# The first two projections of a streaming encoder layer, interleaved block by block

**Profile.** How to read it: one execution, slowest core, us unless ns; L and a number is a source line. 1 busy time by engine, 2 the same in 40 slices (tenths; PEclk the granted TensorE clock), 3 DMA queues, 4 the chain that set the end, 5 groups by cost and what they waited for, 6 DMA issues and landing times.

```text
span 2244.9 us, 37278 instructions
## 1 busy us (share of the span) xinstructions
PE 2160.8 (96%) x14230; PEld 2130.5 (95%) x14230; DVE 1524.6 (68%) x1578; ACT 667.2 (30%) x850; POOL 1144.8 (51%) x783
## 2 busy tenths in 40 slices
PE   7999999999999999999999998989999999898998
PEld 6999999999999999999999998979999999898988
DVE  6576767165757667676757546477777578989866
ACT  4443434113223232323232212232222242433322
POOL 4556555342434334243434243458777768787660
PEclk9999999999999999999999998999999999999999
DMA  3212113431211111121212124423434564433312
GB/s 123 67 58 67 57 57 103 148 95 43 76 55 52 60 47 60 47 64 43 67 45 74 37 84 131 129 80 123 153 128 144 181 199 166 148 105 126 113 61 81
DMA packets 88577, 207.53 MB, mean 92 GB/s; under 512 B 8848, under 2 KB 14096, under 8 KB 87472
## 3 DMA queue, kind: packets, MB, share of 16 engines
q1 hardware_dynamic: 62960, 132.58, 19.2%
q10 hardware_dynamic: 25536, 73.83, 9.7%
HBM read 157.03 MB, written 49.34 MB: 92 GB/s over the span
## 4 chain that ended last, share of the span: by engine, by line
PE 75%; DVE 13%; issue 5%; ACT 3%; DMA 2%; POOL 2%; DVEq 0%; SPq 0%; ACTq 0%; POOLq 0%
PE ps L809 42%; PE ps L1032 21%; PE ps L1131 3%; DVE vt L1709 2%; PE ps L930 2%; DVE acc L1712 2%; DVE form_lo L1712 2%; PE ps L958 1%; DVE tmp L1712 1%; PE ps L976 1%; PE ps L979 1%; DVE snap L1712 1%; ACT vt L1141 1%; DVE xm_lo L1712 1%; PE ps L984 1%
## 5 line engine op out<-in xcount | busy, mean ns | idle before, releaser
L687 POOL TENSOR_TENSOR w_hi<-w_raw,ones 128x512 fp32r<-128x512 f32 x218 | 264.9, 1215 | 837.3 <-PE ps L809 809.1
L809 PE MATMUL ps<-u_hi,w_hi 128*128 128x364 f32 x1560 | 348.1, 331 | 17.1 <-POOL w_lo L690 9.6
L690 POOL TENSOR_TENSOR w_lo<-w_raw,w_hi 128x512 fp32r<-128x512 f32 x218 | 348.3, 1598 | 17.1
L809 PE MATMUL ps<-u_hi,w_lo 128*128 128x364 f32 x1560 | 344.8, 329 | 0.0
L809 PE MATMUL ps<-u_lo,w_hi 128*128 128x364 f32 x1560 | 344.3, 329 | 0.0
L809 PEld LDWEIGHTS ps<-u_hi,w_hi 128*128 128x128 f32 x1560 | 271.0, 189 | 19.6 <-issue 10.6
L809 PEld LDWEIGHTS ps<-u_lo,w_hi 128*128 128x128 f32 x1560 | 271.7, 188 | 0.0
L809 PEld LDWEIGHTS ps<-u_hi,w_lo 128*128 128x128 f32 x1560 | 271.6, 188 | 0.0
L1032 PE MATMUL ps<-form_hi,hi 128*128 128x274 f32 x784 | 169.8, 299 | 27.2 <-DVE small L1712 17.0
L1032 PE MATMUL ps<-form_hi,w_hi 128*128 128x274 f32 x776 | 163.9, 292 | 6.9 <-DVE small L1712 6.5
L1032 PE MATMUL ps<-form_hi,lo 128*128 128x274 f32 x784 | 168.0, 297 | 0.0
(11 more groups left out here) (286 smaller groups left out, 4511.6 us busy)
## 6 DMA issues: line engine op xcount, KB each, us to landing
w_raw<-in_w SPq DMA_DIRECT2D x290, 256.0 KB, 2.6
stage<-hid_forms SPq DMA_DIRECT2D x42, 548.0 KB, 4.0
rstd<-in_w SPq DMA_DIRECT2D x42, 256.0 KB, 2.7
hid_forms<-acc ACTq DMA_DIRECT2D x12, 822.0 KB, 6.6
bc<-out_rows ACTq DMA_DIRECT2D x8, 1092.0 KB, 6.1
hid_forms<-stage ACTq DMA_DIRECT2D x6, 1096.0 KB, 4.4
hid_forms<-acc ACTq DMA_DIRECT2D x6, 1096.0 KB, 4.4
acc<-in_x_t SPq DMA_DIRECT2D x8, 546.0 KB, 8.3
```

The source lines that it names most:

```text
L687: nc.gpsimd.tensor_tensor(w_hi[:, c, :], w_raw[:, c, :], one, ALU.mult).then_inc(s_whi, 1)
L690: nc.gpsimd.tensor_tensor(w_lo[:, c, :], w_raw[:, c, :], w_hi[:, c, :].bitcast(F32), ALU.subtract).then_inc(s_wlo, 1)
L809: mm = nc.tensor.matmul(slots[slot][:, t, :], w, r(k)[:, t * TW:(t + 1) * TW], start=(k == 0 and n == 0), stop=(k == last_k and n == 2))
```

**Old kernel.**

| | before |
|---|---|
| time, median of 3 | 2244.81 us (2244.59 to 2246.16) |
| the profiled execution: time, span | 2246.67 us, 2244.9 us |
| TensorE busy | 2160.8 us (96%) |
| VectorE busy | 1524.6 us (68%) |
| ScalarE busy | 667.2 us (30%) |
| GpSimd busy | 1144.8 us (51%) |
| granted TensorE clock, mean | 0.986 |

**Computes.**

```python
u = rmsnorm(x, norm_mix)                    # x * rsqrt(mean(x*x) + EPS) * gain, D_MODEL = 1024
proj = u @ w_in
xr, gr, xm, zm, pi, pf, ga, gb = parts      # proj, cut along its columns
xr_c, conv_r_new = causal_conv(xr, conv_r, cw_r, cb_r)
h_seq, h_last = rglru(xr_c, h_r, wa, ba, wx, bx, lam)   # gates: block-diagonal products of xr_c
y_a = h_seq * gelu(gr)
mix = sigmoid(ga) * (y_a @ wpa) + sigmoid(gb) * (y_b @ wpb)
x = x + mix @ w_out
x = x + (relu(rmsnorm(x, norm_mlp) @ w_up) ** 2) @ w_down
```

**Patch.** In the first round XR and GR, which have a PSUM slot each, are multiplied in one interleaved order: XR 0, XR 1, GR 0, XR 2, GR 1, XR 3, GR 2, GR 3, XR 4 to 7, the norm's sum over partitions, GR 4, GR 5, the three broadcasts, GR 6, GR 7. The first two weight chunks are therefore the first halves of XR and GR, the next two their second halves; the loads (`sync`), the splits (`gpsimd`) and the counts that TensorE waits for follow that order. The first weight chunk is loaded ahead of everything, the second behind the first block of x. The split of the fourth chunk also waits until VectorE has done the sum of squares. `weight_block` is the old loop body of `product`, taken out as a function. Later rounds are as before.

```diff
     @block.sync
+        sp.dma_start(w_raw[:, 0, :], w_d[0]).then_inc(s_raw[0], 16)
         sp.dma_start(small[:], small_d).then_inc(s_small, 16)
         for j in range(KB):
             sp.dma_start(acc[:, j, :], x_t[j]).then_inc(s_x[j], 16)
-            if j < 2:
-                sp.dma_start(w_raw[:, j, :], w_d[j]).then_inc(s_raw[j], 16)
+            if j == 0:
+                sp.dma_start(w_raw[:, 1, :], w_d[2]).then_inc(s_raw[1], 16)
...
                 at = [5 * n + q for q in range(4)] + [4 * n + D_AO, 4 * n + (D_AO + 1)] + [5 * n + 4]
+                if isinstance(i, int) and n == 0:
+                    at[1], at[2] = at[2], at[1]
...
     @block.gpsimd
         split(0, 0, True)
         split(1, 0, True)
+        split(0, 1, False)
+        pool.wait_ge(s_ssum, KB - 1)
+        split(1, 1, False)
         def both(i):
-            split(0, i + 1, False)
-            split(1, i + 1, False)
-        loop(pool, W_MLP // 2 - 1, both)
+            split(0, i + 2, False)
+            split(1, i + 2, False)
+        loop(pool, W_MLP // 2 - 2, both)
...
     @block.tensor
+        def weight_block(slot, k, last_k, chunk, ws, off, last, rhs_hi, rhs_lo, before=None, done=None):
+            if chunk is not None:
+                pe.wait_ge(s_wlo, chunk + 1)
+            if before is not None:
+                before(k)
+            hi, lo = w_hi[:, ws, off:off + P], w_lo[:, ws, off:off + P]
+            for n, (w, r) in enumerate(((hi, rhs_hi), (hi, rhs_lo), (lo, rhs_hi))):
+                for t in range(TILES):
+                    mm = nc.tensor.matmul(slots[slot][:, t, :], w, r(k)[:, t * TW:(t + 1) * TW],
+                                          start=(k == 0 and n == 0), stop=(k == last_k and n == 2))
+            if last:
+                mm.then_inc(s_chunk, 1)
+            elif k == last_k and done is not None:
+                mm.then_inc(done, 1)
...
+        def first_xr(k):
+            pe.wait_ge(s_nlo, k + 1)
+            weight_block(RG_SLOT[0][XR], k, KB - 1, (0, 2)[k // 4] if k % 4 == 0 else None, 0, (k % 4) * P, k % 4 == 3,
+                         *U)
+
+        def first_gr(k):
+            weight_block(RG_SLOT[0][GR], k, KB - 1, (1, 3)[k // 4] if k % 4 == 0 else None, 1, (k % 4) * P, k % 4 == 3,
+                         *U)
+
+        def first_pair():
+            pe.wait_ge(*rg_free(XR, 0, 0))
+            pe.wait_ge(*rg_free(GR, 0, 0))
+            first_xr(0)
+            first_xr(1)
+            first_gr(0)
+            first_xr(2)
+            first_gr(1)
+            first_xr(3)
+            first_gr(2)
+            first_gr(3)
+            for k in range(4, KB):
+                first_xr(k)
+            first_norm()
+            first_gr(4)
+            first_gr(5)
+            for t in range(TILES):
+                broadcast(t)
+            first_gr(6)
+            first_gr(7)
+
         def rg(i, first=False):
...
-                pe.wait_ge(*rg_free(XR, i, half))
-                product(at[XR], pick(c), *U, before=(lambda k: pe.wait_ge(s_nlo, k + 1)) if start else None)
-                pe.wait_ge(*rg_free(GR, i, half))
                 if start:
-                    first_norm()
-                product(at[GR], pick(c + 2), *U,
-                        before=(lambda k: [broadcast(t) for t in range(TILES)] if k == 1 else None) if start else None)
+                    first_pair()
+                else:
+                    pe.wait_ge(*rg_free(XR, i, half))
+                    product(at[XR], pick(c), *U)
+                    pe.wait_ge(*rg_free(GR, i, half))
+                    product(at[GR], pick(c + 2), *U)
...
     # VectorE, the drain of XR
-            dve.wait_ge(s_chunk, W_RG + 7 * n + 2)
+            dve.wait_ge(s_chunk, W_RG + 7 * n + (3 if isinstance(n, int) and n == 0 else 2))
```

More of the change, by code:

```diff
@@ L796, in _ @@
     def _(pe):
+        def weight_block(slot, k, last_k, chunk, ws, off, last, rhs_hi, rhs_lo, before=None, done=None):
[12 more added lines that the diff above has]
+                mm.then_inc(done, 1)
         def product(slot, blocks, rhs_hi, rhs_lo, before=None, done=None):
-            last_k = len(blocks) - 1
             for k, (chunk, ws, off, last) in enumerate(blocks):
[L801 to L814, removed]
+                weight_block(slot, k, len(blocks) - 1, chunk, ws, off, last, rhs_hi, rhs_lo, before, done)
         def full(chunk):
```

**Estimate beforehand.** The prediction took VectorE, not TensorE, to bound the first 31 us; 6.0 us from four moved blocks plus 0.6 less 0.2 and 0.5 gave 5.9 us, hence 2238.9 us, range 2236.6 to 2241.8 us.

**After the run.** Change in run time: -0.2%.

| | before | after |
|---|---|---|
| time, median of 11 | 2244.81 us (2243.07 to 2249.76) | 2241.56 us (2238.18 to 2243.18) |
| ratio after / before | | 0.998, 95% interval 0.9972 to 0.9988 |
| the profiled execution: time, span | 2246.67 us, 2244.9 us | 2238.32 us, 2236.5 us |
| TensorE busy | 2160.8 us | 2158.7 us |
| granted TensorE clock, mean | 0.986 | 0.986 |

The change makes the kernel faster by 3.25 us between the medians, by about 4.5 us by the ratio, and by 2.7 to 6.3 us by its interval (0.12% and 0.28% of 2244.8 us).

The account below looks back on a forecast made before the run.

Parts of the forecast that it names:

- What bounds this stretch: First 31 us: VectorE busy all of 10 to 30 us; TensorE not the limit, waiting six times for u_lo, 6.3 us.
- Four blocks, 6.0 us: First round: four GR blocks of 1.5 us each move into TensorE's gaps, 6.0 us earlier.
- 0.6 us of the broadcast's wait: Ahead of the broadcasts: two GR blocks cover about 0.6 us in which TensorE stood idle for the broadcast's operand.
- The start, 0.5 us: First loads: x's second block comes behind one more 256 KB load, delaying VectorE's chain by perhaps 0.5 us.
- The third chunk, 0.2 us: Ahead of XR 4: its chunk is split about 1 us later; XR 4 to 7 end near 31.5 instead of 31.3 us.
- Convolution and WA: End of first round: WA starts near 54 us, rx_lo is ready at about 51 us, so WA does not wait.
- Kept to the end: After the first round: TensorE is busy from 100 us on, so the earlier end should reach the kernel's end nearly whole.
- The sum: First round: 6.0 + 0.6 - 0.2 - 0.5 = 5.9 us, GR ending near 42.0 us instead of 47.95.
- The likeliest outcome by the forecast: Whole kernel: faster by over 0.2%, below 2240.3 us, chance 0.8; within 0.2% 0.17, slower 0.03.

Follow-up runs that it names:

- the second trace: The changed kernel with no edit, run again on the same chip as the kernel with the turns undone: 2239.29 us against 2244.47, ratio 0.9973 (0.9963 to 0.9983).

**Why the prediction was right in direction, and which of its costs were too small.**

**What bounds this stretch.** The forecast said that in the first 31 us VectorE's chain of u_lo and sums of squares is the limit and TensorE has room. Right: VectorE was busy all of 10 to 30 us before and all but 0.14 us of it after, and TensorE's work in these 20 us grew from 13.7 to 17.4 us.

**The main cause.** Four GR blocks of 1.5 us run where TensorE stood still for u_lo: the six waits for it of before, 6.3 us in all, are gone. With the change TensorE has 12 blocks ahead of the norm's sum instead of 8 and takes 21.73 instead of 21.51 us for them, and from the sum to the second round it takes 26.62 instead of 33.34 us. With the new load order alone the kernel took 2244.19 us, 0.9998 of before (0.9989 to 1.0008), and the change with the old load order took 2238.72 us, 0.997 (0.9958 to 0.9983): the load order does not carry the gain. With XR 0 to 7 and GR 0 to 3 one after the other and the load order, the chunk order and the two blocks ahead of the broadcasts kept, the kernel took 2245.56 us, 1.0007 of before (0.9997 to 1.0016), against 2239.29 us with the change on the same chip, 0.9973 (0.9963 to 0.9983). So the gain needs the turns. What is lost without them is not their price alone, as in that kernel XR 4 waits 5.08 us for its chunk's split, a wait that the kernel before does not have.

**Four blocks, 6.0 us, and 0.6 us of the broadcast's wait.** Right: 33.34 - 26.62 = 6.72 us. With one GR block instead of two ahead of the broadcasts this stretch was 0.68 us longer, so that term was sized well, too.

**The start, 0.5 us: mis-sized.** The forecast took 0.5 us off because the second block of x comes behind one more load. But the first u_hi came later too, at 7.44 instead of 5.42 us, as one load now stands ahead of the small operands and the first block of x (5.44 us with the change and the old load order). The timeline of the kernel after:

```profile
4.70 1.22 DVE L1761 SCALAR_TENSOR_TENSOR c<-small 128x8 f32<-128x8 f32 x1 [3.74 <-DMA small<-in_small]
6.03 1.28 ACT L1179 ACT_TABLE_LOAD   x1 [6.03 <-DVE c L1761]
...
7.44 1.19 ACT L1179 ACTIVATE u_hi<-acc,small 128x1092 fp32r<-128x1092 f32 x1
```

The little operation on the small operands waited for their landing and took 1.22 us beside GpSimd's first split (0.17 us before), and the table load that opens ScalarE's chain came behind it. In the second trace ScalarE waited for the first block of x instead, until 7.52 us. TensorE's first matmul came 1.35 us later in one trace and 1.11 us in the other. VectorE's chain made it up (u_lo 7 began at 27.54 us, 28.11 before), since the first splits lay across it less, but TensorE now runs without a gap from its first block to GR 3, so for it a late start counts. With the change and the old load order TensorE started at 9.78 us and the norm's sum came at 31.24 instead of 32.68 us.

**The third chunk, 0.2 us: right in one trace, far too small in the other.** The forecast had the chunk that XR 4 needs split about 1 us later than before and took 0.2 us off for it. The split ended 1.90 us later in one trace of the change and 2.45 us later in the other, of which 1.35 and 1.11 us are TensorE's late start. The stretch from the first matmul to the norm's sum grew by 0.22 us in the one and by 2.55 us (24.06 - 21.51) in the other. The mechanism was the one named, XR 4 waits for a chunk whose split can only begin when XR 3 is done, but two things were left out. The split's length changes with where it falls among VectorE's operations: it took 4.35, 5.26 and 5.49 us in three traces with this order of blocks, and 3.58 us in another. And TensorE, which waited 1.65 us in one trace and 2.56 us in the other, came back at the lower clock in the other: granted clock 0.57 from 28 to 32 us, and 1.55 us more from XR 4 to the sum. With XR 3 one block earlier the wait was gone, the stretch took 20.48 us, and the kernel 2237.24 us, 0.9965 of before (0.9951 to 0.9979); that interval overlaps the change's own, so a shorter time is not shown.

The Trainium skill, page "SBUF — State Buffer", section "Who interferes with whom", says that a VectorE instruction with two inputs in SBUF contends with a GpSimd instruction that reads SBUF, for ports that they share and that only one of them holds at a time. The second trace of the change agrees: a GpSimd pass of 1.04 us alone took 2.99 us across VectorE's operations, and the u_lo behind it 2.13 instead of 1.34 us. By its length the pass waited for two VectorE operations, and not only for the one that ran when it was issued.

**Convolution and WA.** The forecast had rx_lo near 51 us and WA near 54 us, no wait. It ended at 52.62 us and WA began at 54.81 us, no wait: right, with 2.2 us to spare, less than was thought.

**Kept to the end.** The forecast let the head's gain reach the end nearly whole. It is kept as far as traces can show it: 5.15 us at the second round and 4.97 us at 1558 us in one trace, 3.07 and 3.19 us in the other. Of the 8.4 us between the two profiled executions the last 3.4 us are not shown to be the change's; the last 685 us vary by 5 us between executions of kernels that are the same there.

**The sum.** Forecast 5.9 us; the head's gain was 5.15 us in one trace (1.35 + 0.22 - 6.72) and 3.07 us in the other (1.11 + 2.55 - 6.73). The medians gave 3.25 us in the first comparison and 5.2 us in the second. The predicted 2238.9 us was 2.7 us below the first measured median, 2241.56 us, and 0.4 us below the second, 2239.29 us; both lie in the range of 2236.6 to 2241.8 us. The likeliest outcome by the forecast, a gain of over 0.2%, is met by the second median (0.23%) and not by the first (0.14%). The forecast 5.9 us lies inside both intervals (2.7 to 6.3 us and 3.8 to 8.3 us), so it is the two traced heads, and not the times, that show it as too large. That the second median comes within 0.4 us of the forecast has luck in it: the one head traced in that series gained 3.07 us. What share of executions pays for the slow split and the lower clock was not counted, as only two were traced.

**What to carry to other kernels.**

Here the work of a second product in the waits of the first paid nearly its full length, as it needed no operand that was not there, but it also made the engine gapless there, and then a late start and the hand-over of a shared buffer count nearly one for one. So order the turns by when they free the shared slot: one block's difference (XR 3 ahead of GR 1) took away a wait of 1.65 to 2.56 us. And where the gain is 0.2%, read stretches between fixed points of several traces, since two profiled executions alone would have told 8.4 us where the medians tell 3.25 and 5.2.

**What the hardware showed that was not expected.**

- The granted clock fell to its lower level between 20 and 40 us in five of the eight traces, and not at the same place: behind a wait of 2.56 us (0.57 from 28 to 32 us), 2.80 us (0.64) and 5.08 us (0.50 from 24 to 28 us), in a row of five waits of 0.41 to 1.80 us (0.57), and once some 10 us behind a wait of 1.03 us, after the norm's 18 matmuls of one column (0.53 from 34 to 37.5 us). Behind a wait of 1.65 us in another trace it stayed at 1.00. A block takes 2.7 us at that level (three times 0.91 us) instead of 1.5, and where it fell in GR 4 and 5 it cost 1.67 us.
- The Trainium skill, page "TensorE: Matmul & The Clock Gate", Part 1, describes the array's clock as throttled by default and released by activity, between 1.2 and 2.4 GHz. The traces agree by the spacing: each kernel's first matmuls start 0.91 us apart in threes, later ones 0.50 us. The granted clock in the profile's rows does not show this start; it reads 1.00 there (kernel after, timeline and then by stretch):

```profile
11.99 1.11 PE L812 MATMUL ps<-u_lo,w_hi 128*128 128x364 f32 x3
12.90 1.11 PE L812 MATMUL ps<-u_hi,w_lo 128*128 128x364 f32 x3
```

```profile
9.00:15.00 6.00, 4.05 (x14) 4.08 (x15) 5.86 (x5) 6.00 (x7) 0.54 (x1) 1.00 1.02 418
```

- With the same loads in the same order, TensorE's first matmul stood anywhere from 9.09 to 10.95 us in six traces. What differed was when the first block of x and the small operands had landed, and how long VectorE's operation on the small operands (0.17 to 1.22 us) and its first u_lo (1.38 to 2.11 us) took; with the old load order it stood at 9.60 and 9.78 us.
